# Splitting the inverse's masks, moving the output gate's projection beside the first inverses, and summing six adaLN pieces on VectorE

**Profiler page.** How to read it: one execution, slowest core, us unless ns; L and a number is a source line. 1 busy time by engine, 2 the same in 40 slices (tenths; PEclk the granted TensorE clock), 3 DMA queues, 4 the chain that set the end, 5 groups by cost and what they waited for, 6 DMA issues and landing times.

```text
span 3094.5 us, 29357 instructions
## 1 busy us (share of the span) xinstructions
PE 2578.2 (83%) x9452; PEld 1461.3 (47%) x9452; DVE 2033.7 (66%) x4779; ACT 720.3 (23%) x1706; POOL 1779.3 (57%) x1631
## 2 busy tenths in 40 slices
PE   7888798798789889899889897976677877777777
PEld 4557463244455433366455554756565622222222
DVE  1335668887675665578999983555854866666654
ACT  2221213233121111233222222321221222222121
POOL 1012577777777676677766673003210777777776
PEclk9999999999999999999999998987887999999999
DMA  7344899999999999999999896300003899999998
GB/s 312 123 138 175 320 411 394 347 360 353 393 410 412 410 411 412 411 401 386 341 325 319 311 330 247 132 28 1 1 33 145 321 388 408 404 406 406 409 403 357
DMA packets 244983, 951.05 MB, mean 307 GB/s; under 512 B 28576, under 2 KB 29024, under 8 KB 228832
## 3 DMA queue, kind: packets, MB, share of 16 engines
q0 software_dynamic: 223472, 809.16, 68.1%
q1 hardware_dynamic: 21360, 140.01, 11.6%
HBM read 947.91 MB, written 1.15 MB: 307 GB/s over the span
## 4 chain that ended last, share of the span: by engine, by line
PE 38%; DMA 21%; POOL 16%; DVE 15%; issue 9%; ACT 2%; SPq 0%; DVEq 0%; POOLq 0%; ACTq 0%
DMA big<-in_peer_v_dram,big 19%; POOL big L1117 16%; PE bank L1351 14%; PE bank L1568 4%; PE bank L390 4%; PE bank L517 3%; PE bank L972 2%; DVE big L1273 2%; PE bank L904 1%; DMA big<-in_peer_u_dram,big 1%; PE bank L2195 1%; DVE big L1896 1%; PE bank L1807 1%; DVE big L1895 1%; PE bank L1820 1%
## 5 line engine op out<-in xcount | busy, mean ns | idle before, releaser
L1351 PE MATMUL bank<-big 128*128 128x512 f32 x2864 | 1391.6, 618 | 261.2 <-DMA big<-in_peer_v_dram,big 253.7
L1273 DVE SCALAR_TENSOR_TENSOR big<-big 128x1024 f32<-128x1024 f32 x768 | 936.1, 1222 | 506.7 <-DMA big<-in_peer_u_dram,big 498.9
L1117 POOL DMA_INDIRECT big<-in_peer_u_dram,big x768 | 837.6, 1091 | 482.7 <-issue 224.1
L1117 POOL DMA_INDIRECT big<-in_peer_v_dram,big x768 | 855.4, 1114 | 304.4 <-issue 167.9
L1351 PEld LDWEIGHTS bank<-big 128*128 128x128 f32 x2864 | 511.8, 193 | 984.9 <-DMA big<-in_peer_v_dram,big 539.2
L1320 ACT ACTIVATE big<-fix,big 128x128 f32<-128x128 f32 x716 | 253.0, 394 | 630.9 <-PE bank L1351 423.6
L390 PE MATMUL bank<-big,cs 128*2 128x256 f32 x768 | 182.7, 394 | 25.3 <-DVE big L413 11.2
L1994 POOL TENSOR_TENSOR big<-big 128x512 f32<-128x512 f32 x20 | 31.4, 1570 | 294.6 <-ACT big L1852 248.0
L972 PE MATMUL bank<-big 128*128 128x256 f32 x768 | 176.3, 388 | 6.8 <-ACT big L983 5.1
L972 PEld LDWEIGHTS bank<-big 128*128 128x128 f32 x768 | 149.6, 196 | 37.1 <-issue 11.5
L1568 PE MATMUL bank<-big 128*128 128x256 f32 x640 | 148.6, 387 | 5.8 <-ACT big L1643 5.8
(11 more groups left out here) (340 smaller groups left out, 2828.2 us busy)
## 6 DMA issues: line engine op xcount, KB each, us to landing
big<-in_wstream_dram SPq DMA_DIRECT2D x124, 1024.0 KB, 7.9
big<-in_peer_u_dram,big POOLq DMA_INDIRECT x768, 7.5
big<-in_peer_v_dram,big POOLq DMA_INDIRECT x768, 7.5
big<-mods_scratch POOLq DMA_DIRECT2D x7, 512.0 KB, 5.2
big<-mods_scratch SPq DMA_DIRECT2D x5, 512.0 KB, 15.8
big<-in_c_dn_dram SPq DMA_DIRECT2D x1, 1216.0 KB, 11.8
R<-in_ctx_in_dram SPq DMA_DIRECT2D x1, 1024.0 KB, 9.9
R<-in_x_dram SPq DMA_DIRECT2D x1, 1024.0 KB, 7.9
```

What stands on the lines that cost most here:

```text
L1117: nc.gpsimd.indirect_dma_start(ring[:, m % RING, :], None, tab(l, which), bass.IndirectOffsetOnAxis(idx[:, g % 4, k:k + 1], 0)).then_inc(l ...
L1273: nc.vector.scalar_tensor_tensor(out=uring[:, m % RING, :], in0=uring[:, m % RING, :], scalar=1.0, in1=hts[t // 2 if l == 0 else 0][:, t % ...
L1351: last = nc.tensor.matmul(yb[half][:, :], diag[:, m % DIAG, :], vring[:, m % RING, half * 512:(half + 1) * 512], start=(row == 0), stop=(r ...
```

**Old kernel.**

- median of 3 runs: 3094.48 us (3093.02 to 3102.95)
- the profiled execution: time, span: 3096.44 us, 3094.5 us
- busy share: PE, DVE, ACT, POOL: 83%, 66%, 23%, 57%
- chain that ended last: PE 38%, DMA 21%, POOL 16%, DVE 15%, issue 9%
- adaLN products, L390: 768 matmul instructions, 182.7 us, mean 394 ns (48 pieces of 16)
- latents' DeltaNet stage: 1903 to 2376 us, DMA nearly idle in its middle

**Computes.**

```python
for l in range(DEPTH):                                   # DEPTH = 2
    mx = jnp.split((jax.nn.silu(c) @ ada_w[l] + ada_b[l])[:, None, :], 6, axis=-1)   # adaLN: (2 rows) x (1024 x 6144)
    mc = jnp.split(jax.nn.silu(c_ctx) @ ada_w[l] + ada_b[l], 6, axis=-1)
    hx = _rms(x) * (1.0 + mx[1]) + mx[0]
    hc = _rms(ctx) * (1.0 + mc[1]) + mc[0]
    ...                                                  # even layer: attention, odd layer: DeltaNet
    x = x + mx[2] * ox
    x = x + mx[5] * _peer(...)

def _dn_project(h, w_in, conv_w, a_log, dt_bias):        # DeltaNet
    z = h @ w_in
    qkv = jax.nn.silu(_dwconv(z[..., :DN_QKV], conv_w))
    ...
    zg = z[..., DN_QKV:DN_QKV + DN_V]                    # the output gate, 1024 columns

    L = jnp.where(strict, jnp.einsum('bhnid,bhnjd->bhnij', kb, k) * decay, 0.0)
    sol = lax.linalg.triangular_solve(jnp.eye(C) + L, rhs, left_side=True, lower=True, unit_diagonal=True)

def _dn_out(o, zg, o_norm, w_out):
    y = _rms(o.transpose(0, 2, 1, 3), o_norm) * jax.nn.silu(zg.reshape(B, S, H, dv))
    return y.reshape(B, S, H * dv) @ w_out
```

**Change tried.** Three parts. (1) Masks: the mask of X is taken right behind X's subtraction and released by itself; the mask of the transposed X has its own semaphore, taken by TensorE ahead of the two products. (2) The gate's projection leaves the projection stage; its eight blocks go as a third member beside the first pair of inverses, from the eighth round on, two blocks in each three rounds, with the 4 weight pieces in one slot of their own; the projections' input moves to another place in memory so that it lives on. (3) adaLN pieces 8 to 13 of layer 0 are summed over their 8 row blocks on VectorE (16 operations of 128 x 256 a piece, for two sides), and TensorE adds over the partitions with two products in place of eight; the pieces go through four slots of their own, the first four loaded ahead of the input projection's weights.

```diff
-        F = Feed(front_slots, f_ld, ada(0, 0, 8) + [W_EVIN + i for i in (6, 7, 0, 1, 2, 3, 4, 5)] + ada(0, 8, 20) + run(W_EVOUT, 4) + run(W_WQ[0], 8))
+        F = Feed(front_slots, f_ld, ada(0, 0, 8) + [W_EVIN + i for i in (6, 7, 0, 1, 2, 3, 4, 5)] + ada(0, 14, 20) + run(W_EVOUT, 4) + run(W_WQ[0], 8))
+        EARLY = tuple(range(8, 14))
+        E = Feed(early_slots, e_ld, ada(0, 8, 14))
...
-        H = Feed(dn_slots, h_ld, run(W_DNIN, 16) + run(W_DNOUT, 4))
+        H = Feed(dn_slots, h_ld, run(W_DNIN, 12) + run(W_DNOUT, 4))
+        Z = Feed([big[:, AT_HT:AT_HT + 2 * D].rearrange("p (k c) -> p k c", k=KD)], [z_ld], run(W_DNIN + 12, 4))
...
+        def pe_ada_sum(n):
+            i = EARLY.index(n)
+            b = fo[0].open(nc.tensor)
+            nc.tensor.wait_ge(esum_ready.sem, i + 1)
+            nc.tensor.matmul(b[0:2, 0:WCH], EARLY_SIDE[0], early_acc[i][:, 0, :], start=True, stop=False)
+            fo[0].close(nc.tensor.matmul(b[0:2, 0:WCH], EARLY_SIDE[1], early_acc[i][:, 1, :], start=False, stop=True))
+
+        def dve_ada_sum(n):
+            i = EARLY.index(n)
+            sc = cs[:, 2, :].rearrange("p (k s) -> p k s", k=KD)
+            j, w = E.get(nc.vector, W_ADA[0] + n)
+            for kk in range(KD):
+                for side in range(2):
+                    count = (i * KD + kk) * 2 + side
+                    acc = early_acc[i][:, side, :]
+                    if kk == 0:
+                        ins = nc.vector.tensor_scalar(acc, w[:, kk, :], sc[:, kk, side:side + 1], None, ALU.mult)
+                    else:
+                        nc.vector.wait_ge(early_step, count - i - 1)
+                        ins = nc.vector.scalar_tensor_tensor(out=acc, in0=w[:, kk, :], scalar=sc[:, kk, side:side + 1], in1=acc,
+                                                             op0=ALU.mult, op1=ALU.add)
...
-                    pe_ada(feed, ADA_AT[j])
+                    pe_ada_sum(ADA_AT[j]) if ADA_AT[j] in EARLY else pe_ada(feed, ADA_AT[j])
...
-                pe_ada(feed, 8)
-                pe_ada(feed, 9)
+                pe_ada_sum(8)
+                pe_ada_sum(9)
...
+            if s == 0:                                   # dve_even, behind dve_norm1
+                latents = dve_latents(dv, s)
+                for n in EARLY:
+                    dve_ada_sum(n)
+                    if n in (9, 10):
+                        yield next(latents)
+                yield from latents
...
-            if s:                                        # pe_odd_project
-                for c in range(4):
-                    j, w = feed.get(nc.tensor, W_DNIN + 12 + c)
-                    for r in range(2):
-                        b = pa.open(nc.tensor)
-                        for kk in range(KD):
-                            last = nc.tensor.matmul(b[:, 0:WCH], o.hT[:, kk, r * P:(r + 1) * P], w[:, kk, :],
-                                                    start=(kk == 0), stop=(kk == KD - 1))
-                        pa.close(last)
-                    feed.used[j] = (pa.full, pa.closed)
-                mark["projected", s] = pa.closed
...
                 nc.tensor.wait_ge(pa.free, job)          # pe_inv, in each level
+                turned_ready.take(nc.tensor)
...
                 if li < LAST:                            # dve_inv, in each level
                     b = dq.take(nc.vector)
                     dq.release(nc.vector.tensor_tensor(b_.X, b_.X, quad(b[:, :]), ALU.subtract))
+                    nc.vector.wait_ge(dq.free, dq.left)
+                    nc.vector.wait_ge(pa.full, mark["reach", s, gp, li])
+                    dve_masks(b_, s, li + 1)
                 b = dq.take(nc.vector)
                 dq.release(nc.vector.tensor_tensor(b_.XT, b_.XT, quad(b[:, :]), ALU.subtract))
                 nc.vector.wait_ge(dq.free, dq.left)
                 if li < LAST:
-                    dve_masks(b_, s, li + 1)
+                    dve_masks_turned(b_, li + 1)
...
+        Z_AT = 7
+        def pe_gate():
+            for _ in range(Z_AT):
+                yield INV_W
+            for c in range(4):
+                j, w = Z.get(nc.tensor, W_DNIN + 12 + c)
+                for r in range(2):
+                    b = pa.open(nc.tensor)
+                    for kk in range(KD):
+                        last = nc.tensor.matmul(b[:, 0:WCH], ox.hT[:, kk, r * P:(r + 1) * P], w[:, kk, :],
+                                                start=(kk == 0), stop=(kk == KD - 1))
+                    pa.close(last)
+                    Z.used[j] = (pa.full, pa.closed)
+                    yield INV_W
+                yield INV_W
...
-            yield from side_by_side(inv(1, 0, 0), inv(1, 1, 1))
+            yield from side_by_side(inv(1, 0, 0), inv(1, 1, 1), gate())
...
+            for j in range(4):                           # SyncE, behind the parameters
+                E.load(sp, wstream, j)
...
             for j in range(8, len(F.order)):
                 F.load(sp, wstream, j)
+                if j in (14, 15):
+                    E.load(sp, wstream, j - 10)
...
             for j in range(len(H.order)):
-                if j == 16:
+                if j == 12:
+                    for z in range(4):
+                        Z.load(sp, wstream, z)
                     for done in mark["dn_done"]:
                         sp.wait_ge(*done)
                 H.load(sp, wstream, j)
```

More of the change, by code:

```diff
@@ L215, in build @@
         h_ld = [sem(f"dn_weights_landed{i}") for i in range(4)]
+        z_ld = sem("gate_weights_landed")
+        e_ld = [sem(f"early_ada_landed{i}") for i in range(4)]
+        esum_ready, early_step = Signal(sem("early_sum_ready")), sem("early_sum_step")
         q_ld = [sem(f"last_queries_landed{i}") for i in range(6)]
@@ L268, in build @@
         vring = big[:, RING * D:2 * RING * D].rearrange("p (s d) -> p s d", s=RING)
-        front_slots = [big[:, i * 2048:(i + 1) * 2048].rearrange("p (k c) -> p k c", k=KD) for i in range(8)]
+        front_slots = [big[:, i * 2048:(i + 1) * 2048].rearrange("p (k c) -> p k c", k=KD) for i in (6, 7, 0, 1, 2, 3, 4, 5)]
         ht0 = big[:, AT_HT:AT_HT + 2 * D].rearrange("p (t d) -> p t d", t=2)
@@ L341, in build @@
         run = lambda a, n: [a + i for i in range(n)]
-        F = Feed(front_slots, f_ld, ada(0, 0, 8) + [W_EVIN + i for i in (6, 7, 0, 1, 2, 3, 4, 5)] + ada(0, 8, 20) + run(W_EVOUT, 4) + run(W_WQ[0], 8))
+        F = Feed(front_slots, f_ld, ada(0, 0, 8) + [W_EVIN + i for i in (6, 7, 0, 1, 2, 3, 4, 5)] + ada(0, 14, 20) + run(W_EVOUT, 4) + run(W_WQ[0], 8))
+        EARLY = tuple(range(8, 14))
+        early_slots = [v.rearrange("p (k c) -> p k c", k=KD) for v in (big[:, AT_QT:AT_QT + 2048], big[:, AT_QT + 2048:AT_QT + 4096], kflat[:, 0:2048], kflat[:, 2048:4096])]
+        E = Feed(early_slots, e_ld, ada(0, 8, 14))
+        early_acc = [v[:, i * 512:(i + 1) * 512].rearrange("p (s c) -> p s c", s=2) for v in (ytmp, diag.rearrange("p s c -> p (s c)"), gate2c) for i in range(2)]
+        EARLY_SIDE = [stat[:, 0, 73:75], stat[:, 0, 72:74]]
         GF = Feed(side_slots, g_ld, ada(0, 20, 24) + [W_EVIN + i for i in (6, 7, 0, 1, 2, 3, 4, 5)] + run(W_EVOUT, 4) + run(W_WQ[0], 8) + ada(1, 0, 24) + run(W_DNIN + 4, 8))
-        H = Feed(dn_slots, h_ld, run(W_DNIN, 16) + run(W_DNOUT, 4))
+        H = Feed(dn_slots, h_ld, run(W_DNIN, 12) + run(W_DNOUT, 4))
+        Z = Feed([big[:, AT_HT:AT_HT + 2 * D].rearrange("p (k c) -> p k c", k=KD)], [z_ld], run(W_DNIN + 12, 4))
         AT_LAST = AT_CDN + PART_W["dn"]
@@ L353, in ring_clear @@
             if l == 0:
-                return F.used[32 + 4 * which + i]
-            return H.used[16 + i] if which else (xn_ready.sem, xn_ready.made)
+                return F.used[26 + 4 * which + i]
+            return H.used[12 + i] if which else (xn_ready.sem, xn_ready.made)
         def tile_list(l):
@@ L377, in dve_silu @@
             silu_in.take(nc.vector)
+            dv(nc.vector.memset(stat[:, 0, 72:75], 0.0))
+            dv(nc.vector.memset(stat[:, 0, 73:74], 1.0))
             dv(nc.vector.tensor_scalar_add(cs[:, 1, :], cs[:, 1, :], 1.0))
@@ L392, in pe_ada @@
             feed.used[j] = (fo_.full, fo_.closed)
+        def pe_ada_sum(n):
[18 more added lines that the diff above has]
+                                                             op0=ALU.mult, op1=ALU.add)
+                    if (kk, side) == (KD - 1, 1):
+                        esum_ready.give(ins)
+                        E.used[j] = (esum_ready.sem, esum_ready.made)
+                    else:
+                        ins.then_inc(early_step, 1)
         def pe_ada_turn(n):
@@ L1036, in dve_even @@
                 dve_lambda(dv)
-            yield from no_work((3,) * (16 if s else 12))
-            yield from dve_latents(dv, s)
+            if s == 0:
[5 more added lines that the diff above has]
+                yield from latents
+            else:
+                yield from no_work((3,) * 16)
```

(32 more changed lines are left out.)

2 lines of the change are left out of this document (1 added, 1 removed).

**Outcome.** The edit hardly moved the run time (-0.41%).

| | before | after |
|---|---|---|
| median, 13 runs each | 3096.45 us (3089.04 to 3106.64) | 3084.71 us (3064.43 to 3098.07) |
| ratio | | 0.9959, interval 0.9942 to 0.9976 |
| profiled execution: time, span | 3096.44, 3094.5 us | 3078.89, 3077.0 us |

The kernel is faster by 0.41% (0.24 to 0.58), about 13 us where 23.5 were forecast.

A forecast was written before the change was run, and what follows sets the result against it. Three stretches, each bound differently: TensorE alone ahead of the latents' first inverses, levels leaving TensorE idle about half the time, attention keeping TensorE busy. -25.5 + 13 - 3 - 8 = -23.5 us gave 3071 us, range 3056 to 3086.

The forecast's parts named there:

- The stage as a whole, forecast 15.5 us shorter: Latents' DeltaNet: minus 25.5 us ahead of the inverses, plus 13 us beside the first pair, minus 3 us for the masks.
- The -25.5: Ahead of the latents' first inverses: VectorE waits 25.7 us for the gate's 128 matmuls; moving them out gives minus 25.5 us.
- The +13: First pair of inverses: two gate blocks per level overfill TensorE's idle time; levels go from 10.6 to 14 to 15 us, three levels.
- The masks' term: Inverses: the reach starts before the transposed subtraction and its mask, about 1.4 us less per level; minus 3 us in all.
- the gate would hide the masks in the first pair: Latents' first pair of inverses: the gate blocks hide the split masks' gain of about 1.4 us per level.
- little would be left of them behind it: Second pair of inverses: VectorE's scans fill most of the masks' gain of about 1.4 us per level; minus 3 us.
- The front, forecast 8 us shorter: Attention, TensorE busy 70.1 of 76 us: four summed pieces, each 2.7 us shorter, a little given back; minus 8 us.
- pieces 8 and 9, outside it, at nothing: Front, outside attention: the other two summed pieces ran while VectorE normalised heads, so summing them gains nothing.
- The way to slower that I named: Single slot and blocks stretch levels to 19 us, eating the 25.5; late weights cost the front 8: 3104 us; slower 0.04.

**Why the prediction was right in its direction and nearly twice too large.**

- **Main cause of the outcome.** The kernel is 0.41% faster (ratio 0.9959, 0.9942 to 0.9976; a second set of runs 0.9941) because the latents' DeltaNet stage is 17.5 us shorter, 478.9 in place of 496.4 us. Nearly all of that is the split masks: put into the old kernel by themselves they shorten the stage by 14.6 us, to 481.8; the gate's move by itself shortens it by 3.6, to 492.8, and with gate and adaLN sums but the masks together it takes 493.5. All six profiles with both parts in the latents' stage, from four kernels, with and without the sums, have 478.8 to 482.3 us for it.
- **The stage as a whole, forecast 15.5 us shorter, measured 17.5: near by luck, as two wrong terms cancelled.** Moving the gate's projection out from ahead of the inverses was put at -25.5, its return beside the first pair at +13, the masks at -3. (A pair of inverses is counted here from its first reach product to the first product behind its last level.) The -25.5 was right: with the gate's move alone the inverses start 25.4 us earlier. The +13 was mis-sized: moved alone, the gate made the first pair 16.2 us longer from the first reach on (69.7 in place of 53.5) and the second pair 6.0 us longer (65.6 in place of 59.6), 22 us in all. The levels with gate blocks took 13.8 and 14.0 us, as forecast, but the first of them took 19.6, with a block of 4.7 us and the first wait for a load in it. The second pair, whose code is as before, had a granted clock of 0.78 over its 65.6 us, against 0.86 over 59.6; the forecast had nothing for it.
- **The masks' term was mis-sized too, and its working missed the clock.** Forecast were 1.4 us less a level, hidden by the gate in the first pair and mostly by VectorE's scans in the second, 3 us in all; measured were 14.6. With the split masks alone in the old kernel the first pair's four levels fell from 40.5 to 30.4 us, about 2.5 a level, but not because two VectorE steps of 0.7 us left the path. In two levels of the second lane (group of heads), each 10.3 us before and 7.6 now, VectorE's part is 5.7 us before and 5.5 now; the second product, 1.1 us, left the path, since the reach no longer waits for the transposed X that hangs on it, and the reach and the first product became 1.4 us shorter (1.77 to 1.16 and 1.71 to 0.91) as the granted clock of a level rose from 0.83 to 1.00. TensorE had been idle 2.43 us ahead of a reach before and 1.95 after. What made the clock stay up was not tested. Only in that lane's first level, at the low clock in both kernels, did VectorE's part fall, by 1.5 us.
- **How a mask of 0.68 us becomes one of 1.75.** In the trace of before the mask that the second lane's reach waits for takes 1.75 us, while GpSimd forms its own product of 128 x 512; the split masks on the path take 1.28 and 1.49 us in a later level. The Trainium skill, "SBUF — State Buffer", in "SBUF: two separate sides", says that VectorE with two SBUF inputs and a GpSimd operation that reads SBUF take turns on a shared pair of ports, the later one waiting for the whole of the other. The trace agrees: the mask begins at 2112.84, GpSimd's product ends at 2114.04, and the mask ends 0.55 us later.
- **That the gate would hide the masks in the first pair was right; that little would be left of them behind it was not.** The first pair takes 70.0 us in the kernel with both, 69.7 with the gate alone, 43.3 with the masks alone. Beside the gate the masks' gain is in the second pair: 65.6 us with the gate alone, 56.7 with both (58.3 to 59.4 in the other six profiles with split masks), with a granted clock of 0.78 and 0.89; and from there to the output part another 2.7 us. So the 14.6 us that the masks bring without the gate, and the 14.6 beside it (493.5 to 478.9), come from different places; that they agree is chance.
- **What the move of the projection is worth beside split masks.** It takes 25 us off ahead of the first inverses and puts 26.7 back in the first pair. The stage is 481.8 us with the masks alone and 478.9 with both; the six profiles with both reach up to 482.3, so this 2.9 us is within their spread. On the path of the changed kernel, 15.5 us are waits for the load of the gate's single slot; a second slot was not tried.
- **The front, forecast 8 us shorter, was 3.9: the step that failed, together with the cost in the first PEER below.** These two took from the outcome what the sum had promised. The forecast took each of the four pieces in the attention as 2.7 us less work for TensorE and put pieces 8 and 9, outside it, at nothing. The time for the four pieces' products was there to be won: with the sums alone in the old kernel the context's output projection began 12.1 us earlier. In the changed kernel's profile TensorE's clock stayed at 1.2 GHz from 121.9 to 156.0 us, where it had been so from 128.4 to 138.7, and the same scores product took 1.22 us in place of 0.70. What went before: pieces 8 and 9 had kept TensorE busy while VectorE normalised the heads (8.4 of 14 us from 116 to 130 us, now 4.3). With only these two put back on TensorE the half clock was 10.2 us, the output projection began at 208.2 us, 11.6 earlier than before, and the kernel took 3074.99 us (0.9931, interval 0.9908 to 0.9953, which overlaps that of the changed kernel).
- **How long the half clock lasts is not settled by the program.** All five profiles with the two pieces on TensorE have 10.2 us of it; of six without, four have 34.1 and two 17.1 us, one kernel having both. The Trainium skill, "TensorE: Matmul & The Clock Gate", Part 1, says that the activity is looked at in a window that runs freely, so that the same kernel meets it differently from run to run. The traces agree as to the variation, 17.1 against 34.1 us for one kernel; the window itself no run here shows. Whether the spread of the changed kernel's times (3064 to 3098 us) comes from this alone is not shown: 7 us between the two cases are, the rest is not.
- **A cost that the sum did not have, the other part of the failure.** The time between the front and the latents' DeltaNet was put at nothing. The masks were split in the context's inverses as well, which are woven into the first PEER, where VectorE is busy 364 of 416 us. From the 769th gather to the DeltaNet that stretch took 416.5 to 420.7 us in five profiles with the split (mean 418.7) and 415.6 to 416.8 in six without it (mean 416.2): 2.5 us. With the context's masks together again the kernel took 3074.75 us (0.9921) and, in another set of runs, 3072.31 (0.9931), against 0.9959 and 0.9941 of the changed kernel. By their medians the two pairs differ by 10 and 5 us; the traces account for 2.5, and the remainder stays open, as the intervals overlap and the kernel with gate and masks but without the sums had 416.5 us there.
- **The sum after the runs**: 17.5 for the stage, 3.9 for the front, less 2.5 in the first PEER, 18.9 us; the profiled execution shows 17.5, the two sets of runs 12.7 and 18.3 by their ratios. The gathers between 280 and 1487 us spread by themselves from 1266.5 to 1277.5 us, counted from the output projection, over kernels that have the same work there, which is as large as the difference. Of the 10.8 us between the forecast and the first set of runs, the front and the first PEER explain 6.6 and the stage goes 2 us the other way; the remaining 6 us lie within that spread and are not explained.
- The way to slower that I named (each level at 19 us, late weights for the input projection costing the front 8 us) came in one part only: the first of the three levels took 19.4 us in the first lane, the others 13.9 and 15.1. The input projection began at 52.78 us, where it had been 52.75.

**What to carry to other kernels.**

Work that looks free because it fills a wait may be what keeps TensorE's clock up: when such work is taken out, read the clock in the stretch behind it, and leave a piece in. When a step is split to let the next engine start sooner, follow one whole turn of the chain in the timeline before and after: the steps that leave the path can be on another engine than the split one (here a product of 1.1 us), the very step on the path can be far longer than the group's usual one (1.75 us beside a GpSimd product, 0.68 alone), and shorter waits can bring TensorE's clock back (1.4 us a level). Split it only in the stage where that engine waits. Work moved beside a chain is only free as far as the chain leaves the engine idle: once the masks had made the levels short, the moved projection gave 25 us and took 27 back there.

**What the runs showed of the hardware.**

- TensorE at half clock although busy: from 139 to 156 us it was busy 16.8 of 17 us and its granted clock stayed at 0.50, while a kernel with the same instructions up to there was granted 1.00.
- The clock in the first pair of inverses: when the masks were split, three levels of 10.3 us at a granted clock of 0.83 became levels of 5.9, 7.6 and 7.6 us at 1.00, and the first product of a level, eight matmul instructions, went from 1.71 to 0.91 us on the chain.
- With the gate moved and the masks together, the second pair of inverses, whose code is unchanged, took 64.9 and 65.6 us in two kernels against 59.5 and 59.6 in the two that have neither, and 56.7 to 59.4 in the seven profiles with split masks. The granted clock of that stretch was 0.78 with the gate alone (67 us) and 0.86 before (61 us); over the second pair of the changed kernel it was 0.89:

```profile
2211.00:2278.00 67.00, 51.59 (x362) 47.34 (x363) 45.15 (x80) 10.24 (x21) 24.77 (x22) 0.78 0.03 6
```

```profile
2214.00:2275.00 61.00, 45.42 (x364) 41.22 (x361) 45.66 (x81) 9.88 (x21) 25.45 (x22) 0.86 0.02 6
```

```profile
2201.40:2258.10 56.70, 42.55 (x352) 38.95 (x352) 46.65 (x86) 8.99 (x18) 23.00 (x18) 0.89 0.00 1
```

Why the clock falls differently there was not tested.
